# Two blocks in one launch: the expert loops of the PE placed in instruction memory, the router's products in column strips, and context work moved ahead of the experts

### What does this kernel compute?

```python
def moe_swiglu(h, w_router, w_gate, w_up, w_down):      # 8 experts, 3584 hidden, top 2
    logits = (h @ w_router).astype(jnp.float32)
    top_val, top_idx = lax.top_k(logits, TOP_K)
    top_w = jax.nn.softmax(top_val, axis=-1)
    gates = jnp.sum(jax.nn.one_hot(top_idx, N_EXPERTS, dtype=jnp.float32) * top_w[..., None], axis=-2)
    out = jnp.zeros_like(h)
    for e in range(N_EXPERTS):
        y = swiglu(h, w_gate[e], w_up[e], w_down[e])
        out = out + gates[..., e:e + 1].astype(h.dtype) * y
    return out

# first block, layer 1
h = h + stick_breaking_mixer(rms_norm(h, attn_norm[1]), k_shared, v_shared, w_q, w_out)
h = h + moe_swiglu(rms_norm(h, ffn_norm[1]), ...)
# second block, layer 0: mod(c) = silu(c) @ ada_w + ada_b, in 6 groups
h_lat = modulate(rms_norm_2(lat, norm1_g[0]), sh1, sc1)
h_ctx = modulate(rms_norm_2(cx, norm1_g[0]), csh1, csc1)
```

### What does the change do?

It does five things. (1) The up loops of the PE begin at slot 0 of an instruction fetch block (256 instructions), and (2) expert 0's first turn is no longer unrolled but part of the loop; the semaphores that it waits on are raised by one for this. (3) The router's products are made with the router as the stationary side, in four strips of 32 output partitions; a product with parts of the identity turns their sums to logits, one tile of 128 tokens at a time. The residual's products stand between them. (4) The context's turned products stand between the steps of routing, their columns are written by ScalarE alone, and the `place` products are made in experts 0, 1 and 2 (two, four and two experts' worth). (5) In the attention the last modulation group is turned ahead of the last scores.

```diff
-        keys(3), stay(2), ada_turned(a2), ada_products(a3), queries(3), scores(3), ada_turned(a3)
+        keys(3), stay(2), ada_turned(a2), ada_products(a3), queries(3), ada_turned(a3), scores(3)
...
+        def residual(t, half):
...
+                claim(pe, 2 * t + half)
+                pe.wait_ge(dve_done.sem, added[t])
+                nc.tensor.matmul(ps[:, 2 * t + half, :], ident, h[:, t, half * 512:half * 512 + 512],
+                                 start=True, stop=False, skip_group_check=True)
...
+        def router_parts(t):
...
+                for k in range(KT):
+                    j = k % LANES
+                    last = nc.tensor.matmul(ps[32 * j:32 * j + 32, 4, t * P:t * P + P],
+                                            c("router", EXPERTS * k, EXPERTS * k + 32), xT[:, k, t * P:t * P + P],
+                                            start=(k < LANES), stop=(k >= LANES))
...
+        def logits(t):
...
+                pe.wait_ge(dve_done.sem, parts_copied[t])
+                logits_made.append(pe_done.by(nc.tensor.matmul(
+                    ps[:, 5, 32 * t:32 * t + 32].rearrange("p (j n) -> p j n", j=LANES), parts[:, t, :],
+                    ident.rearrange("p (j m) -> p j m", j=LANES)[:, :, 0:EXPERTS], start=True, stop=True)))
...
+        residual(0, 0), residual(0, 1), router_parts(0), copy_parts(0)
+        finish()
+        logits(0), best(0), residual(1, 0), router_parts(1), copy_parts(1), logits(1)
+        ctx_turned(0, 0), ctx_columns(0, 0), residual(1, 1), best(1)
...
         ranks_summed = pe_done.n
+        ctx_turned(0, 1)
...
+        ctx_turned(1, 0)
+
         @block.tensor
         def _(pe):
-            claim(pe, 5, 6, 7)
+            claim(pe, 5)
             pe.wait_ge(dve_done.sem, first_picked)
             gather(pe, 0)
+        ctx_turned(1, 1)
+        ctx_columns(1, 0), ctx_columns(1, 1)
...
-                for s in range(RING if e == 0 else 0):
-                    pe.wait_ge(landed[slot(s)], wait_of(s))
-                    hid_made(pe, s - (2 if 2 <= s < 6 else RING if s == 6 else 3))
-                    up_products(ring[:, slot(s), :].rearrange("p (k n) -> p k n", k=KT), s)
-                with pe.Fori(turns * e if e else 1, turns * e + turns) as g:
+                with nc.Fori(turns * e, turns * e + turns, engines=[nc.tensor.engine],
+                             head_slot={nc.tensor.engine: 0}) as g:
...
+                else:
+                    wait_marks(pe, ctx_marks)
+                    pe.wait_ge(moe_rows, 1)
+                    place_products(range(0, 2), 7).then_inc(moe_rows, 1)
...
-                    pe.wait_ge(moe_rows, 1)
-                    place_products(0).then_inc(moe_rows, 1)
-                    pe.wait_ge(moe_rows_out, 2)
-                    place_products(4).then_inc(moe_rows, 1)
-                    pe.wait_ge(moe_rows_out, 4)
-                    ctx_products(0).then_inc(moe_ctx, 1)
-                    pe.wait_ge(moe_ctx_out, 2)
-                    ctx_products(1).then_inc(moe_ctx, 1)
-                    pe.wait_ge(moe_ctx_out, 4)
+                    pe.wait_ge(moe_rows_out, 1)
+                if 1 <= e <= 2:
+                    pe.wait_ge(moe_tokens, e + 2)
+                if e == 1:
+                    place_products(range(2, 6), 4).then_inc(moe_rows, 1)
+                if e == 2:
+                    place_products(range(6, 8), 4).then_inc(moe_rows, 1)
```

More of the change, by code:

```diff
@@ L341, in out_stage @@
         def out_stage(src, ktiles, ntt, x, outs_of, diag, gate=None, hidden_ready=None, kept=None, last_rows=None,
-                      gates_known=0, rows_ready=None, rows_free=()):
+                      gates_known=0, rows_ready=None, rows_free=(), added=None):
             down = [[6, 7, 4, 5][0:ntt], [0, 1, 2, 3] if ntt == 4 else [4, 5]]
@@ L410, in _ @@
                         dve_done.by(nc.vector.tensor_tensor(xs, xs, ps[:, b, :], ALU.add))
+                if added is not None and n == 1:
+                    added.append(dve_done.n)
                 @block.scalar
@@ L1673, in build @@
         xT = hT[:, :, SEQ:2 * SEQ]
-        finish, ready = out_stage(oT, KT, TT, lambda t: h[:, t, :], lambda t: [(xT, c("ffn1"), None)], None, kept=xn)
-        finish()
+        added = []
+        finish, ready = out_stage(oT, KT, TT, lambda t: h[:, t, :], lambda t: [(xT, c("ffn1"), None)], None, kept=xn,
+                                  added=added)
         hid = take(F_MOE, CAP)
@@ L1696, in build @@
         flag = small[:, 274:275].bitcast(U32)
[L1698 to L1702, removed]
-                for k in range(KT):
-                    last = nc.tensor.matmul(ps[:, 4, t * EXPERTS:(t + 1) * EXPERTS], xT[:, k, t * P:t * P + P],
-                                            wr[:, k, :], start=(k == 0), stop=(k == KT - 1))
-            pe_done.by(last)
+        gate_diag = take(TT, EXPERTS, P)
@@ new lines, in build, with _ @@
+        parts = take(TT, P)
+        parts_made, parts_copied, logits_made = [], [], []
+        def residual(t, half):
+            @block.tensor
+            def _(pe):
+                claim(pe, 2 * t + half)
[3 more added lines that the diff above has]
+        def router_parts(t):
+            @block.tensor
+            def _(pe):
+                claim(pe, 4)
+                wait_marks(pe, ready[t])
+                for k in range(KT):
+                    j = k % LANES
+                    last = nc.tensor.matmul(ps[32 * j:32 * j + 32, 4, t * P:t * P + P],
+                                            c("router", EXPERTS * k, EXPERTS * k + 32), xT[:, k, t * P:t * P + P],
+                                            start=(k < LANES), stop=(k >= LANES))
+                parts_made.append(pe_done.by(last))
@@ new lines, in copy_parts, with _ @@
+        def copy_parts(t):
+            @block.vector
+            def _(dve):
+                dve.wait_ge(pe_done.sem, parts_made[t])
+                parts_copied.append(dve_done.by(nc.vector.tensor_copy(parts[:, t, :], ps[:, 4, t * P:t * P + P])))
+        def logits(t):
+            @block.tensor
+            def _(pe):
+                claim(pe, 5)
[3 more added lines that the diff above has]
+                    ident.rearrange("p (j m) -> p j m", j=LANES)[:, :, 0:EXPERTS], start=True, stop=True)))
@@ new lines, in best, with _ @@
+        def best(t):
+            @block.vector
+            def _(dve):
+                dve.wait_ge(pe_done.sem, logits_made[t])
+                link(dve, dve_done, nc.vector.tensor_reduce(
+                    lg[:, t, :], ps[:, 5, 32 * t:32 * t + 32].rearrange("p (j n) -> p n j", j=LANES), AXX, ALU.add))
+                link(dve, dve_done, nc.vector.max(top[:, t, :], lg[:, t, :]))
+                link(dve, dve_done, nc.vector.max_index(idx[:, t, :], top[:, t, :], lg[:, t, :]))
+        turned_marks = {}
@@ new lines, in ctx_turned, with _ @@
+        def ctx_turned(t, q):
+            @block.tensor
+            def _(pe):
+                claim(pe, 6 + q)
+                pe.wait_ge(dve_done.sem, ctx_scaled)
+                for j in range(4):
+                    last = nc.tensor.matmul(ps[:, 6 + q, j * P:j * P + P],
+                                            cx[:, t, (4 * q + j) * P:(4 * q + j + 1) * P], ctx_diag[:, t, :],
+                                            start=True, stop=True)
+                turned_marks[t, q] = pe_done.by(last)
@@ new lines, in ctx_columns, with _ @@
+        def ctx_columns(t, q):
+            (_, _), (gain, shift) = first_mod
+            @block.scalar
+            def _(act):
+                act.wait_ge(pe_done.sem, turned_marks[t, q])
+                for j in range(4):
+                    k = 4 * q + j
+                    last = nc.scalar.activation(hT[:, k, t * P:t * P + P], ps[:, 6 + q, j * P:j * P + P], ACT.Identity,
+                                                bias=shift[:, k:k + 1], scale=gain[:, k:k + 1])
+                freed[6 + q] = [(act_done, act_done.by(last))]
@@ L1725, in _ @@
         def _(pe):
[L1726 to L1729, removed]
             pe.wait_ge(dve_done.sem, now_chosen)
@@ L1745, in _ @@
             act_done.by(nc.scalar.activation(wsel[:, :, 1], wsel[:, :, 0], ACT.Exp))
-        gate_diag = take(TT, EXPERTS, P)
+        exps_known = act_done.n
+        ctx_columns(0, 1)
         def pick_of(dve, e):
@@ L1777, in gates_now @@
             link(dve, dve_done, nc.vector.tensor_tensor(rest, rest, gates, ALU.mult))
-        exps_known = act_done.n
         def gates_on_diagonal(t):
@@ L1783, in gates_on_diagonal, with place_products @@
                 gates[:, t, :].unsqueeze(2).to_broadcast([P, EXPERTS, P]), ALU.mult)
-        def place_products(first):
-            for e in range(first, first + 4):
+        def place_products(experts, bank):
+            for e in experts:
                 for t in range(TT):
                     o = (e % 2) * SEQ + t * P
```

(44 more changed lines are left out.)

### Where does the old version spend its time?

The page is one execution under the profiler, slowest core; times in us unless marked ns, Lnnn a source line. Parts: engine busy times, 40 slices in busy tenths (PEclk is TensorE's granted clock), DMA queues, the critical chain, the costliest instruction groups (busy, mean ns, idle before and its releaser), DMA issues. The chain is left out here.

```text
span 2821.1 us, 73458 instructions
## 1 busy us (share of the span) xinstructions
PE 2627.6 (93%) x32386; PEld 2066.7 (73%) x32386; DVE 900.7 (32%) x2014; ACT 416.5 (15%) x1076; POOL 88.9 (3%) x138
## 2 busy tenths in 40 slices
PE   8979998989899999999998898989999999898998
PEld 4848857659899899899897446875888744555983
DVE  1120052112100000010002324663565675233776
ACT  2010001001000000000001211222222210131330
POOL 0000000000000000000000002210000000000000
PEclk9989999989999999999999999999999999999999
DMA  6973435529899999999994111001222244302441
GB/s 259 362 292 135 151 147 209 239 90 386 346 414 421 406 412 416 415 414 421 410 421 162 45 60 46 3 2 60 75 90 90 75 164 164 120 16 75 153 162 75
DMA packets 81695, 592.37 MB, mean 210 GB/s; under 512 B 9057, under 2 KB 9185, under 8 KB 10337
## 3 DMA queue, kind: packets, MB, share of 16 engines
q1 hardware_dynamic: 81360, 589.52, 52.4%
q10 hardware_dynamic: 144, 0.07, 0.0%
HBM read 588.51 MB, written 1.05 MB: 209 GB/s over the span
## 5 line engine op out<-in xcount | busy, mean ns | idle before, releaser
L1862 PE MATMUL ps<-arena,ring 128*64 128x80 f32 x14336 | 503.6, 233 | 32.2 <-issue 31.1
L1862 PEld LDWEIGHTS ps<-arena,ring 128*64 128x64 f32 x14336 | 499.1, 137 | 36.0 <-issue 34.7
L1126 PE MATMUL ps<-ring,arena 128*128 128x512 f32 x616 | 266.9, 593 | 2.7 <-DVE arena L1151 2.7
L1871 PE MATMUL ps<-arena,ring 128*64 128x80 f32 x7168 | 254.2, 233 | 11.7 <-issue 11.5
L1871 PEld LDWEIGHTS ps<-arena,ring 128*64 128x64 f32 x7168 | 250.1, 137 | 14.6 <-issue 14.3
L1126 PEld LDWEIGHTS ps<-ring,arena 128*128 128x128 f32 x616 | 116.3, 190 | 149.0 <-issue 146.4
L2001 DVE TENSOR_TENSOR arena<-arena,ps 128x80 f32<-128x80 f32 x224 | 53.4, 238 | 470.1 <-ACT arena L1981 470.1
L3240 PE MATMUL ps<-hT,ring 128*128 128x256 f32 (+1 forms) x1056 | 182.6, 330 | 4.1 <-ACT par L3367 2.1
L3240 PEld LDWEIGHTS ps<-hT,ring 128*128 128x128 f32 x1056 | 162.6, 193 | 18.9 <-DVE hT L479 2.2
L1981 ACT ACTIVATE arena<-ps 128x80 f32<-128x80 f32 x224 | 53.3, 238 | 752.9 <-PE ps L1862 752.9
L1010 PE MATMUL ps<-hT,ring 128*128 128x256 f32 (+1 forms) x736 | 152.7, 370 | 2.6 <-ACT hT L482 2.6
(11 more groups left out here) (529 smaller groups left out, 2878.9 us busy)
## 6 DMA issues: line engine op xcount, KB each, us to landing
ring<-in_stream SPq DMA_DIRECT2D x555, 1024.0 KB, 8.1
par<-in_params SPq DMA_DIRECT2D x1, 3405.0 KB, 16.5
h<-in_x SPq DMA_DIRECT2D x2, 512.0 KB, 4.5
cx<-in_ctx SPq DMA_DIRECT2D x2, 512.0 KB, 18.1
out<-h SPq DMA_DIRECT2D x4, 256.0 KB, 2.0
par<-in_params SPq DMA_DIRECT2D x1, 873.0 KB, 6.6
par<-in_params ACTq DMA_DIRECT2D x1, 68.0 KB, 4.3
```

The costliest lines, as they stand in the source:

```text
L1126: last = nc.tensor.matmul(ps[:, SEVEN[name], :], lhs, rhs, start=(i == 0), stop=(i == nk - 1))
L1862: last = nc.tensor.matmul(ps[m:m + 64, up_bank[j], half * P:half * P + CAP], w[:, k, half * P + m:half * P + m + 64], hTe[:, k, :], start= ...
L1871: last = nc.tensor.matmul(ps[m:m + 64, 6 + q // 4, (q % 4) * P:(q % 4) * P + CAP], w[:, j, q * P + m:q * P + m + 64], hid[:, 2 * d + j, :] ...
```

### How long did it take before?

| what | value |
|---|---|
| time, median of 3 runs | 2821.41 us (2817.68 to 2822.77) |
| the profiled execution: its time / its span | 2822.9 us / 2821.1 us |
| PE (matmul) busy | 2627.6 us, 93% of the span |
| PE weight loads busy | 2066.7 us, 73% |
| VectorE / ScalarE / GpSimd busy | 900.7 / 416.5 / 88.9 us |
| granted TensorE clock, mean | 0.98 |
| bytes moved | 592.37 MB, mean 210 GB/s |
| up tiles of the experts (L1862) | 503.6 us busy, 14336 records |
| down tiles of the experts (L1871) | 254.2 us busy, 7168 records |

### What did the forecast say?

The prediction took the PE to set the end everywhere the change acts, with the DMA also at its limit during the experts. It summed 3.5 + 5 + 9 + 1.5 + 5 = 24 us, so 2797 us, 2786 to 2812 with 80% chance.

### What happened to the run time?

The edit saved 1.0% of the run time.

| | before | after |
|---|---|---|
| time, median | 2822.09 us (2817.68 to 2823.75, 4 runs) | 2793.20 us (2789.69 to 2795.38, 4 runs) |
| ratio after / before, 95% interval | | 0.9896 [0.9881, 0.9912] |
| the profiled execution: its time / its span | 2822.9 / 2821.1 us | 2792.4 / 2790.6 us |
| start to the last attention output product | 605.6 us | 595.7 us |
| from there to the first up product | 26.5 us | 16.6 us |

The kernel is 29.3 us faster (0.0104 x 2822.09; 24.8 to 33.6). The stages are differences of start times in the two profiled executions, "last output product" being taken as the start of the turning products that follow it. They sum to 30.5 us: 9.9 + 9.9 + 14.3 gained, 1.6 + 2.0 lost.

A forecast was written before the change was run, and what follows sets the result against it.

The forecast's parts named there:

- Attention, forecast 3.5 us: Ahead of the value products: turning the last modulation group earlier removes most of the 4.15 us wait, about 3.5 us.
- Routing, forecast 5 us: Between attention and experts: cheaper router products, residual products filling waits, less about 3 us of context products; 5 us saved.
- The strips, priced at 3.8 us (6.8 to 3): In routing: 6.8 us of 8-column router products become strips, estimated at 3 us with their turning product.
- That the choice of experts would become an open wait: In routing: the residual's products, moved into earlier waits, no longer hide the choice of experts; no separate size given.
- the context's products an added cost: In routing: about 3 us of context products come in and count against the saving.
- Expert 0's pause, forecast 9 us net: Expert 0: two context steps of 2.05 us with 1.6 us wait each and two short copy waits leave; about 9 us.
- its loop, 1.5 us: Expert 0's up tiles: looping them removes one or two of the 1.3 us instruction stalls, 1.5 us.
- Placing the up loops, forecast 5 us: Up loops aligned to a fetch block: 1 us saved for each of seven experts, cut to 5 us by the DMA.
- That the down loop is what gains: Down loops: an expert whose head lay near a block edge had no stall there, where others lost 1.4 us.
- where a stall falls: Up loops: stalls of 1.3 us fall in a loop's first turn, 127 records apart; alignment fixes where, without removing them.
- The DMA cap: Experts: DMA at its limit, 414 GB/s from 750 us, so later savings are limited; placing cut to 5 us.
- The slower way: Eight loop entries each wait for a whole block, some 6 us each; 48 us more against 19 saved, about 2850 us.

### Why the prediction held, and which of its steps did not

The kernel went from 2822.1 to 2793.2 us; 2797 was forecast, with 2786 to 2812 as the range. The total is near in part by luck: two terms that were too small (attention and routing) stand against one that was too large (the placing).

**The main cause.** The PE set the end, and it lost its waits and the slow stretches behind them. The gain lies in three places where it waited: expert 0's pause with its loop (14.3 us), the routing (9.9 us) and the wait ahead of the value products (about 6.3 us). In the last two a good part of it is the PE's clock, not the waits. Before, the PE was busy 1.8 of 5 us around the norm, and the granted clock was then 0.51 for 13 us; after, it is 1.00 throughout the routing. An estimate from rows at either clock: router 7.0 to 3.6 us, residual 6.1 to 3.8, gather 4.1 to 2.4, so 7.4 us of the routing's gain are clock. Its longer waits shrank from 6.2 to 1.6 us, and 4.1 us of context products came in. Three runs tested what fills and waits do to the clock there. With the residual's products alone moved into the norm's waits, the router's 32 records took 3.6 instead of 7.0 us, but the clock fell behind the router instead of ahead of it (0.53 for the next 14 us, with a 2.0 us wait for the choice of experts in them), and the kernel was no faster (ratio 0.9996, interval 0.9983 to 1.0008): routing took 5.6 us less, expert 0 3.7 us more. With the router's old 8-column products in the changed order, the clock stayed at 1.00 and routing took 18.0 us against 16.6. With the context's products left out of the changed kernel's gaps, the clock fell around the gather (0.64 over 4 us, 64 records in 3.9 instead of 2.4 us) and routing took 17.1 us, with 4.1 us less to do. The Trainium skill, "TensorE: Matmul & The Clock Gate", section "Loop structure matters more than you think", says that the order of the loop nest decides whether the matmuls stay at the high clock. Here it was the order of unrolled steps, and the runs agree as far as that goes: 0.51 for 13 us in the one order, 1.00 in the other.

**Attention, forecast 3.5 us.** The prediction had most of the 4.15 us wait ahead of the value products go when the last modulation group is turned earlier. The failed part is that only the wait was counted. The 32 value products behind it took 15.67 us before and 13.90 us after, with a granted clock of 0.90 from 554 to 571 us before and 1.00 from 546 to 563 us after. With the modulation group put back behind the scores, the wait of 4.15 us and a row of 15.52 us returned together. Wait and clock give 5.9 us; another 0.35 us is a shorter wait ahead of the scores.

**Routing, forecast 5 us.** This step failed by half: 9.9 us. It took the router's 6.8 us and the residual's 6.1 us as prices of the work, but those rows stood at half clock. The strips, priced at 3.8 us (6.8 to 3), brought 1.4 us; the order brought the other 8.5. That the choice of experts would become an open wait, and the context's products an added cost, was wrong here too: the products fill that wait.

**Expert 0's pause, forecast 9 us net, and its loop, 1.5 us.** Both right. The pause, the PE's `place` and context products between expert 0's up and down tiles with waits for copies, went from 13.0 to 1.1 us: 4.8 us of waits and 4.1 us of context products left it, and 3.0 us of place products came back in experts 1 and 2. That is 8.9 us net. The stalls of expert 0 went from 7.1 to 5.3 us. With the context's two steps simply left out of the old pause, expert 0 took 7.9 us less and the PE never waited for a tile in the experts; experts 1 to 7 took 2.5 us more, and the kernel was faster by a ratio of 0.9955 (0.9936 to 0.9975).

**Placing the up loops, forecast 5 us.** Right as a price against the same code unplaced (751.3 against 747.0 us for experts 1 to 7 with the placing taken away), wrong as a term of this sum. The kernel before was not placed either, but its loops happened to lie well: 745.4 us, without the 3.0 us of place products. Its stalls of the "issue" kind in the up and down loops of experts 1 to 7 were 35.5 us (31.1 + 11.5 less expert 0's 7.1), after the change 32.9, and with the placing taken away 37.7 (42.8 less expert 0's 5.1). So experts 1 to 7 gained 1.4 us on equal work, not 5. Over all traces, four kernels with placed loops took 743.4 to 745.0 us on equal work and four without took 745.4 to 748.3, so the placing is worth about 3 us and the kernel before was the luckiest of the unplaced. That the down loop is what gains was read well: its stalls in experts 1 to 7 were 6.1 to 7.4 us in the placed kernels and 10.1 to 14.6 in the others. So was where a stall falls: in the first turn of a loop, 127 records apart. The Trainium skill, "Runtime: NRT & Kernel Launch", section "Instruction fetch mechanics", says that the PE's instruction memory holds 2048 instructions and is refilled in blocks of 256. 127 records with their weight loads are 254 instructions, so the traces agree with the block. A turn of seven tiles is 448 records, or 896 instructions with their loads, and the later turns have no stall, so at least that much stays; 2048 itself is shown by no run here.

**The DMA cap.** The prediction held that later savings were limited by the weight stream. It cut the placing's 7 us to 5 for that. The stream was at a share of 0.97 in expert 0 and 0.99 in expert 1, and the PE waited for no tile in the experts of any trace. The savings there were too small to test the cap, and it stays open.

**The slower way.** As the way to a slower kernel the prediction had each entry of a placed loop wait for a whole block of instructions, 48 us in all. Not seen: at the jump from expert 0 to expert 1 the up tiles follow the down tiles without a gap (they start at 716.15 us, behind a row that ends at 716.25 us), and the first stall comes 126 records later with 0.9 us. No stall stands at the entry of experts 2 to 7 either.

**What is not of the change.** 3.4 us of the profiled difference lie ahead of 540 us, where both kernels do the same work. Nearly all of it (3.3 us) is two rows of 32 records at 436 and 444 us, each behind the same wait of 2.36 us in both kernels, which took 5.44 us in the one and 3.81 in the other. The granted clock from 440 to 500 us was 0.97 and 1.00, and in the six other kernels 0.94 to 1.00, whether or not they had the change. So the same wait does not always bring the clock down. 2.0 us were lost again behind the experts, where the eight traces lie between 1322 and 1335 us. Single profiles of this kernel carry a few us of such differences, and the times of one kernel spread by up to 21 us (2788.6 to 2809.5 us with the loops unplaced).

### What carries over to other kernels?

Before pricing a matmul row, look at the granted clock of its window: a row at 0.5 costs twice what it will cost once the waits ahead of it are filled. When only some waits of a sparse stretch are filled, look where the slow stretch went: with only the first ones filled here it moved to the next one left open and the kernel was no faster, while waits of 0.7 to 1.7 us left open in the otherwise full order cost 0.5 us. Independent work of another stage, here the next block's context norm, is worth moving into such gaps even where it has a cheap place elsewhere; here its 4.1 us cost nothing and its old place cost 7.3.

### What did the runs show of the hardware?

- Narrow products did not lower the clock by themselves: 16 records with 8 moving columns took 1.92 us, twice, in a stretch with a granted clock of 1.00. At a clock of 0.51 all 32 took 7.0 us.
- In strips of 32 output partitions, with 128 moving columns, the same products took 0.65 us for 16 records, a third of the 8-column form's time at the same clock.
- The place of the up loops in instruction memory changed the stalls of the down loop behind them more than their own: placed, the up loops stalled 27.7 us and the down loops 10.5; unplaced, 24.8 and 18.0.
- The same wait was followed by a fall of the clock in one execution and not in another: behind a wait of 2.36 us, 32 records took 5.44 us in one kernel and 3.81 us in the other, on the same work.
